# Reordering VectorE's work around the expert gates: dots of tile 0 first, two tiles' lists in turn, more gathered rows ahead of the gate products

**Profile.** The page is one execution under the profiler, slowest core; times in us unless marked ns, Lnnn a source line. Parts: engine busy times, 40 slices in busy tenths (PEclk is TensorE's granted clock), DMA queues, the critical chain, the costliest instruction groups (busy, mean ns, idle before and its releaser), DMA issues.

```text
span 3648.2 us, 33253 instructions
## 1 busy us (share of the span) xinstructions
PE 2970.1 (81%) x11580; PEld 2007.5 (55%) x11580; DVE 2199.9 (60%) x4190; ACT 561.3 (15%) x1339; POOL 1251.7 (34%) x1028
## 2 busy tenths in 40 slices
PE   8898874798685988889979978999657998877990
PEld 6447541587542655555465557678555465545540
DVE  0215579973975666466632327388797866764468
ACT  0101110001940000000023321110085000000000
POOL 0000023352345566445500000013641356664464
PEclk9999985799797999999989979999878999988995
DMA  8225369887579899989911115367965899998897
GB/s 324 71 70 193 130 244 354 311 343 279 181 290 387 348 406 378 350 331 411 398 66 58 47 58 185 104 211 269 411 220 174 293 411 406 406 382 347 316 409 299
DMA packets 260812, 991.36 MB, mean 272 GB/s; under 512 B 24628, under 2 KB 57652, under 8 KB 227124
## 3 DMA queue, kind: packets, MB, share of 16 engines
q0 software_dynamic: 147456, 536.94, 38.8%
q1 hardware_dynamic: 109856, 438.33, 32.0%
q10 hardware_dynamic: 3352, 14.18, 1.0%
HBM read 970.32 MB, written 19.04 MB: 271 GB/s over the span
## 4 chain that ended last, share of the span: by engine, by line
PE 51%; DMA 24%; DVE 10%; ACT 7%; issue 3%; POOL 3%; SPq 1%; DVEq 0%; ACTq 0%; POOLq 0%
PE psum L672 16%; PE psum L684 14%; DMA big<-in_v,idx 8%; PE psum L520 5%; DMA wring<-in_wstream 5%; PE psum L486 5%; DMA wring<-in_d 4%; POOL big L1644 3%; ACT rows L922 3%; DMA rows<-in_d 2%; PE psum L594 2%; DMA big<-in_u,idx 2%; PE psum L711 2%; PE psum L567 2%; ACT rows L925 1%
## 5 line engine op out<-in xcount | busy, mean ns | idle before, releaser
L1644 POOL DMA_INDIRECT big<-in_u,idx x512 | 636.9, 1244 | 1637.2 <-DVE idx L1291 776.2
L1644 POOL DMA_INDIRECT big<-in_v,idx x512 | 614.7, 1200 | 725.9 <-DVE hs L1381 531.7
L1381 DVE SCALAR_TENSOR_TENSOR hs<-big,dots,hs 128x1024 f32<-128x1024 f32 x512 | 651.3, 1286 | 237.0 <-DMA big<-in_v,idx 235.8
L1371 DVE CUSTOM_DVE_ANT_0 big<-big,hs 128x1024 f32<-128x1024 f32 x512 | 616.9, 1223 | 172.7 <-DMA big<-in_u,idx 165.9
L672 PE MATMUL psum<-hT,wring 128*128 128x256 f32 x2720 | 613.5, 386 | 84.8 <-DMA wring<-in_d 84.8
L684 PE MATMUL psum<-wring,big 128*128 128x512 f32 x1376 | 606.3, 596 | 45.2 <-DMA wring<-in_v 43.7
L672 PEld LDWEIGHTS psum<-hT,wring 128*128 128x128 f32 x2720 | 527.4, 194 | 179.9 <-issue 107.3
L684 PEld LDWEIGHTS psum<-wring,big 128*128 128x128 f32 x1376 | 262.8, 191 | 359.7 <-issue 310.6
L672 PE MATMUL psum<-hT,rows 128*128 128x256 f32 x1376 | 312.1, 386 | 66.2 <-DMA rows<-in_d 66.2
L672 PEld LDWEIGHTS psum<-hT,rows 128*128 128x128 f32 x1376 | 266.6, 194 | 114.6 <-issue 78.1
L897 ACT ACTIVATE big<-psum 128x512 f32<-128x512 f32 x128 | 76.5, 597 | 1619.4 <-PE psum L672 1619.4
(11 more groups left out here) (181 smaller groups left out, 2463.4 us busy)
## 6 DMA issues: line engine op xcount, KB each, us to landing
wring<-in_wstream SPq DMA_DIRECT2D x116, 1024.0 KB, 5.0
wring<-in_v SPq DMA_DIRECT2D x86, 1024.0 KB, 9.4
wring<-in_d SPq DMA_DIRECT2D x85, 1024.0 KB, 8.0
rows<-in_d SPq DMA_DIRECT2D x43, 1024.0 KB, 8.0
rows<-in_v SPq DMA_DIRECT2D x42, 1024.0 KB, 9.3
spread<-wring SPq DMA_DIRECT2D x32, 512.0 KB, 4.4
big<-spread SPq DMA_DIRECT2D x16, 1024.0 KB, 31.1
big<-in_wfirst SPq DMA_DIRECT2D x8, 1024.0 KB, 22.3
```

The source lines that it names most:

```text
L1371: dve.tensor_tensor_reduce(buf, buf, hs[:, t, :], 1.0, 0.0, ALU.mult, ALU.add, dots[:, t, s:s + 1]).then_inc(g_used, 1)
L1381: dve.scalar_tensor_tensor(total, ring[:, q % RING, :], dots[:, t, s:s + 1], total, ALU.mult, ALU.add).then_inc(g_used, 1)
L1644: pool.indirect_dma_start(ring[:, q % RING, :], None, table, bass.IndirectOffsetOnAxis(ap=idx[:, t, s:s + 1], axis=0)).then_inc(g_got[q % ...
```

**Old kernel.**

| | before |
|---|---|
| median of 3 runs | 3650.26 us (3639.43 to 3656.84) |
| the profiled execution | 3650.02 us, span 3648.2 us |
| PE busy | 2970.1 us (81%) |
| DVE busy | 2199.9 us (60%) |
| ACT busy | 561.3 us (15%) |
| POOL busy | 1251.7 us (34%) |
| DMA | 991.36 MB, mean 272 GB/s |

**Reference program.**

```python
def peer(h, w_q, sub_keys, u, v):              # 512 tokens, d = 1024
    q = (ht @ w_q).reshape(t, 8, 2, 128)
    sub_scores = einsum('thpd,hpkd->thpk', q, sub_keys)       # 16 lists of 128 scores per token
    s_top, i_top = top_k(sub_scores, 16)
    cand_s = s_top[:, :, 0, :, None] + s_top[:, :, 1, None, :]    # 16 x 16 per head
    best_s, best_pos = top_k(cand_s, 16)
    expert_idx = take_along_axis(cand_i, best_pos)            # 8 x 16 = 128 experts per token
    gates = softmax(best_s)
    act = gelu(einsum('td,ted->te', xb, u[expert_idx]))
    return einsum('te,ted->td', gates * act, v[expert_idx])   # u, v: 16384 x 1024
```

**Change tried.** The takes come first (18), then the pieces of tiles 2 and 3 in turn with one take after each. Layer 0 then does the pieces of tile 1 with two takes ahead of each; layer 1 does them after the gate products, as before, but one in three takes. The gate products stand after 192 takes (128 before) in layer 0 and after 128 (104 before) in layer 1, and in both layers one take stands beside each of the 32 units (in layer 1 before, beside 24 of them). ScalarE's exponentials and its gelu of tile 0 move among its 32 dense chunks, and the chunks are weighted at other takes. Tile 3 gets scratch memory of its own.

```diff
-G0_AT = (128, 104)
-ROUTE_FIRST = (True, False)
-WEIGH_AT = ((55, 8), (24, 8))
-GELU1_AT = (24, W_PAIRS)
-SOFT1_AT = 10
+G0_AT = (192, 128)
+TILE1_FIRST = (True, False)
+EARLY = 18
+WEIGH_AT = ((48, 7), (28, 8))
+SOFT0_AT = (0, 14)
+SOFT1_AT = (20, W_PAIRS + 10)
+GELU0_AT = (12, W_PAIRS)
+GELU1_AT = (17, 26)
+GATES0_END = (96, 92)
...
-        in_rest = Scratch(rows[:, 1:3, :].rearrange("p a b -> p (a b)"), 2)
+        in_rest = [None] + [Scratch(mem.rearrange("p a b -> p (a b)"), 2)
+                            for mem in (rows[:, 1:3, :], rows[:, 1:3, :], hs[:, 2:4, :])]
...
                 for i, n in enumerate(FIRST_ORDER):
+                    if i == SOFT0_AT[L]:
+                        soft(L, 0)
+                    if i == SOFT1_AT[L]:
+                        soft(L, 1)
+                    if i == GELU0_AT[L]:
+                        gelus(L, 0)
                     dense_acts(L, n, pos_first(L, i))
-                soft(L, 0)
-                if ROUTE_FIRST[L]:
-                    soft(L, 1)
...
             def experts(L):
...
-                for n in range(G0_AT[L]):
-                    take(L, n)
-                    if ROUTE_FIRST[L]:
-                        if n % 2 and n // 2 < before:
-                            route_piece(L, n // 2)
-                    elif n < before:
-                        route_piece(L, n)
...
+                takes(EARLY)
+                for i in range(LISTS // 2):
+                    for t in (2, 3):
+                        route_piece(L, t, i)
+                        takes(1)
+                for i in range(LISTS // 2, PIECES):
+                    for t in (2, 3):
+                        route_piece(L, t, i)
+                        takes(1)
+                gate_weights(L, 0)
+                if L == 0:
+                    finish_gate()
+                    for i in range(PIECES):
+                        takes(2)
+                        route_piece(L, 1, i)
+                    gate_weights(L, 1)
+                    takes(SLOTS - 10 - n)
+                    ada_finish()
+                takes(G0_AT[L] - n)
+                if TILE1_FIRST[L]:
+                    gate_weights_end(L, 1)
                 dve.wait_ge(sel_ok, DENSE * (L + 1))
-                to = G0_AT[L] + UNITS_G if ROUTE_FIRST[L] else SLOTS
-                window_gates(L, lambda u: take(L, G0_AT[L] + u) if G0_AT[L] + u < to else None)
+                to = G0_AT[L] + UNITS_G
+                window_gates(L, lambda u: take(L, G0_AT[L] + u))
```

More of the change, by code:

```diff
@@ L955, in dense_experts @@
                 selected(L)
-                if G0_AT[L] == SLOTS:
+                if GELU0_AT[L] == W_PAIRS:
                     gelus(L, 0)
                 second_hot(L)
-                if G0_AT[L] < SLOTS:
-                    gelus(L, 0)
                 if L == 1:
@@ L964, in dense_experts @@
                     dense_acts(L, W_PAIRS + m, pos_u(L, m))
-                    if m == SOFT1_AT and not ROUTE_FIRST[L]:
+                    if W_PAIRS + m == SOFT1_AT[L]:
                         soft(L, 1)
@@ L968, in dense_experts @@
                         gelus(L, 1)
-                if GELU1_AT[L] == W_PAIRS:
-                    gelus(L, 1)
             def forget():
@@ L1248, in route_lists @@
             def route_lists(L, t, i, g):
-                r = in_rest if t else in_hs
+                r = in_rest[t] if t else in_hs
                 stage, tv, tif, tv4, ti4 = r.stage, r.tv, r.tif, r.tv4, r.ti4
@@ L1260, in route_heads @@
             def route_heads(L, t, i, g):
-                r, n = in_rest if t else in_hs, g * TOPK
+                r, n = in_rest[t] if t else in_hs, g * TOPK
                 full = [P, g, TOPK, TOPK]
@@ L1331, in route, with route_piece @@
                 dve.wait_ge(idx_ok[L], 2)
-            def route_piece(L, n):
-                t, i = ROUTED[n // PIECES], n % PIECES
+            def route_piece(L, t, i):
                 if i < LISTS // 2:
@@ L1473, in experts @@
             def experts(L):
-                before = len(ROUTED) * PIECES if ROUTE_FIRST[L] else 2 * PIECES
-                parts = 2 if ROUTE_FIRST[L] else 1
-                for n in range(G0_AT[L]):
-                    take(L, n)
-                    if ROUTE_FIRST[L]:
-                        if n % 2 and n // 2 < before:
-                            route_piece(L, n // 2)
-                    elif n < before:
-                        route_piece(L, n)
[L1484 to L1493, removed]
+                n = 0
@@ new lines, in takes @@
+                def takes(count):
+                    nonlocal n
+                    for _ in range(count):
+                        if n == GATES0_END[L]:
+                            gate_weights_end(L, 0)
+                        take(L, n)
+                        n += 1
+                takes(EARLY)
[7 more added lines that the diff above has]
+                        takes(1)
@@ L1500, in experts @@
                     i = n - to
[L1501 to L1504, removed]
+                    if not TILE1_FIRST[L]:
+                        if i % 3 == 2 and i // 3 < PIECES:
+                            route_piece(L, 1, i // 3)
+                        if i == 3 * PIECES:
                             gate_weights(L, 1)
```

**Outcome.** Run time went down by 2.7%.

The changed kernel takes 3547.19 us, median of 4 runs (3542.92 to 3555.76); the kernel before, measured beside it, takes 3646.44 us. The ratio is 0.9733, with a 95% interval of 0.9711 to 0.9754: 99 us faster, against the 36 us that were forecast (3614 us), and outside the range (3585 to 3648 us). One of run 3's ten executions took 7347.6 us, against 3629 to 3648 us for the other nine, for a reason that no run shows; it is in the median given there and not in the ratio.

The account below looks back on a forecast made before the run. Each layer's expert part was taken to end when both the takes and TensorE's dense chunks end, sharing a full DMA. Layer 1 gains 41 us, layer 0 about 0: 3650 - 41 + 5 = 3614 us, range 3585 to 3648 us.

Parts of the forecast that it names:

- 32 takes leave the tail: 32 x 1.28 = 41 us: Layer 1's end: 160 takes lie behind the gates in place of 128, each take priced 1.28 us of DMA; 41 us gained.
- If the gates still start near 2650 us, where the 32 chunks end: Layer 1: condition for the 41 us gain, that the gate products start no later than before despite more takes ahead.
- TensorE's stream after the gates isn't shortened: Layer 0 behind the gates: TensorE's dense chunks take as long as before, so 64 earlier takes (82 us) gain little.
- the layer gains some 8 us at most: Layer 0: gain if gates start at 901 us as before; 5 to 10 us of gate delay makes it about 0.
- The change fills the first wait: VectorE's 119.2 us wait for tile 2's scores, over two layers, is filled with 18 dots and tile 3's lists.
- The gates' own stretch is set by ScalarE: In the gates: ScalarE, 90.63 of 100 us busy, sets the length of this stretch, which doesn't change.
- The strongest way to the other side: Gelu before layer 0's chunk 12 delays gates some 50 us, layer 1's take 128 late: 3670 us; slower by over 0.5%: 0.10.

Follow-up runs that it names:

- run 3: The changed kernel with the old order of pieces and takes ahead of the gates, everything else as changed; 3636.71 us, ratio 0.998.

**Why the prediction was wrong.**

A layer's expert part ends with two streams: the "takes" (GpSimd gathers a row per token, VectorE makes a dot with it or adds it up) and TensorE's dense chunks of u and v. The direction was forecast rightly, and so was the idle DMA time that the change fills; the size was not, 99 us in place of 36, and neither was the way to it. Sum by layers, from the traces: layer 0 gave 17 us where a loss of about 5 was forecast, layer 1 gave 85 us where 41 were.

**The main cause, and the term that was left out.** The prediction said that layer 1 gains by the 32 takes that leave its tail, 41 us, and named no other bound there. It overlooked that ScalarE's gelu of tile 1 stood behind its last dense chunk, so that tile 1's adds couldn't start before TensorE had made that chunk. Before the change VectorE waited 32.7 us for it. With more takes done ahead this wait becomes longer, and the gain is lost in it. The change also moved this gelu behind chunk 26 of the last 32 u chunks. With that gelu alone put back, the changed kernel took 3586.6 us, 39 us more; VectorE then stood 92.4 us ahead of tile 1's adds, with the DMA at a share of 0.53, and the adds ended 211 us after the last chunk, as they had before (212 us). The same move alone in the kernel before gave only 17.5 us (3625.7 us). So the largest single part of the surprise is this pair: takes brought forward, and a gelu that lets them count.

**"32 takes leave the tail: 32 x 1.28 = 41 us".** This is the step that failed. With the gelu put back, layer 1 is 41.5 us shorter than before, which looks like a hit, but it is a coincidence of size and not the step that was argued. With 128 adds always behind the last chunk, no take could leave the tail: the sum was made with an end set by the takes, and the end was set by TensorE's last u chunk plus 128 adds. The 41 us are TensorE's: its v products started 11.5 us sooner, and from there the last u chunk came after 591.6 us, not 620.6. These 29 us are waits for chunks: behind the gates of layer 1 TensorE waited 82.5 us for its chunks before the change, 57.4 us with the gelu put back and 57.6 us in the changed kernel. They came back when tile 1's pieces of the top 16 search, which the change spreads over one in three takes, were packed one a take again: 84.5 us of waits and 618.9 us to the last u chunk. With them spread but the gates and the weighting at the old takes it was 611.3 us, so the spacing gave its full size only beside the other changes. The prediction had no term for that spacing. (In the kernel before, TensorE's products stopped at 3550 us, not near 3560 as was read; the adds then ran alone until 3623 us.)

**"If the gates still start near 2650 us, where the 32 chunks end".** The chunks ended 40 us sooner: the last u product ahead of the gates starts at 2610.5 us, and the trace before has TensorE waiting 39.8 us for VectorE's gates. So there was room for gates earlier than before, even with 24 more takes ahead of them. The new order supplied them: with the old order put back alone, v started 51.1 us later in layer 1 and 28.6 us later in layer 0 than in the changed kernel, and the kernel took 3636.7 us, nearly all the gain gone.

**"TensorE's stream after the gates isn't shortened", layer 0.** This step is wrong. The gates did come later, by 29 us and not by the 5 to 10 that were counted: ScalarE's gelu of tile 0 now stands ahead of chunk 12 and waited 56.6 us for the dots, and TensorE stood 30.4 us for ScalarE. But from v's start to the last v product TensorE needed 733 us, not 770. In the three other kernels that have the gates after take 192 it was 728 to 735 us, and in the one that has the new order and the gates after take 128 it was 771 us, with v starting within 5 us of the same time; the kernel before, with only layer 1's gelu moved, took 763 us on this stretch, so single executions differ by some 7 us. The time is again in TensorE's waits for chunks: 98 to 99 us in the kernel before and in the one with the gates after take 128, 59 us in the changed kernel. All but some 0.5 us of them lie before the last u chunk's end. The quiet end of the changed kernel's layer 0 (126 us at a DMA share of 0.53) isn't where it came from, as with the gates after take 128 TensorE was busy for 140.5 of the last 141 us at a share of 1.02. The kernel with the gates after take 128 also has the chunks' weighting and tile 1's gelu at the old takes; the gelu is excluded, since putting it back alone left 728 us. So the 37 us belong to the takes ahead of the gates together with the weighting that goes with them, which weren't taken apart. One thing goes with it in all kernels, without being shown as the cause: the `big<-spread` transfers, which fetch the gate products for the weighting in the same SyncE queue as the chunks, landed after a median (over both layers) of 21.1 to 23.1 us with the gates after take 192 and 30.7 to 31.1 us otherwise.

**"the layer gains some 8 us at most".** Had the stream kept its length, the bound was less: the layer's last operation started 9.7 us after the last v product before the change, and 4.1 us after it in the changed kernel, where no take is left. That is 5.6 us.

**"The change fills the first wait".** Right: VectorE's wait for scores went from 119.2 to 13.9 us.

**"The gates' own stretch is set by ScalarE".** Its length hardly changed, as was said (from VectorE's first gate operation to v's start 140.5 and 137.4 us in layer 0, 137.9 and 139.6 us in layer 1). That ScalarE sets it isn't shown: in the 100 us read for it, it was busy for 90.63 us and VectorE for 95.43.

**The strongest way to the other side** was half real: the gates of layer 0 did come late by ScalarE's early gelu (29 us of the 50 feared), but TensorE's end moved 12 us the other way.

**What no step counted:** the spacing of tile 1's pieces. Packed again, one a take, the changed kernel took 3582.8 us, 36 us more.

The parts don't add. Alone, the new order (with ScalarE's early gelu of tile 0) gave 18 us, all but the new order 7 us, and the move of tile 1's gelu 17.5 us; together they gave 99 us.

**What to carry to other kernels.**

When work is moved ahead of a barrier, follow it to the end of the stage and ask of each later step what still holds it: here an operation of 0.3 us, queued behind a chunk that was late, took back 39 us. A wait read in the old trace (33 us) doesn't say what the dependence is worth: taking it away gave 17.5 us in the old kernel, and in the new one, where more work in front was done early, the wait had grown to 92 us. And when two streams share a DMA that is full, neither has a fixed length: count what the one gives back when the other is ahead or has ended.

**What the runs showed of the hardware.**

DMA time that is left unused early in a stage wasn't won back later, though the bytes are the same. Two kernels that differ only in how VectorE's pieces behind layer 1's gates are spaced did the same work from v's start to tile 1's adds: 1490 matmuls, 224 operations of GpSimd and some 196 MB. With the pieces spread it took 522 us, with the pieces packed 551 us (the lines give, in this order, PE, PEld, DVE, ACT and POOL busy, the granted clock as a share of full speed, the DMA share and GB/s):

```profile
2765.00:3287.00 522.00, 464.41 (x1490) 288.58 (x1490) 357.01 (x644) 18.83 (x30) 273.00 (x224) 0.95 0.97 375
2772.00:3323.00 551.00, 466.41 (x1490) 289.28 (x1491) 356.05 (x644) 18.83 (x30) 277.74 (x224) 0.92 0.93 355
```

Packed, the DMA was left at 0.75 for the first 98 us (0.95 spread) and then ran at 1.00, and TensorE lost 21.5 us in the next 106 us (84.17 against 105.67 us busy), which it never won back.

The highest mean rate of one of the page's slices was 413 GB/s in the changed kernel (411 in the kernel before). The Trainium skill's page "DMA: Bandwidth & Descriptors" puts the ceiling of a core's fabric at 435 GB/s in its section "Where 436 GB/s comes from"; the traces stay below it and agree. The same section gives about 358 GB/s as a core's limit to HBM, and says that this is what binds transfers between HBM and SBUF. With one core running, this kernel, which reads 970 of its 991 MB from HBM, went above that in both kernels' slices, and the measurement decides.
